# Asking for the recurrence's first modulation piece ahead of the second gate weights and the second group's forget and query weights

**Trace summary.** The page is one execution under the profiler, slowest core; times in us unless marked ns, Lnnn a source line. Parts: engine busy times, 40 slices in busy tenths (PEclk is TensorE's granted clock), DMA queues, the critical chain, the costliest instruction groups (busy, mean ns, idle before and its releaser), DMA issues.

```text
span 2056.2 us, 33037 instructions; the slowest of 8 cores (2029.7 to 2056.2 us)
## 1 busy us (share of the span) xinstructions
PE 1818.1 (88%) x12185; PEld 975.2 (47%) x12356; DVE 849.4 (41%) x1431; ACT 606.3 (29%) x1264; POOL 363.3 (18%) x498
## 2 busy tenths in 40 slices
PE   0117999999999988999898989999999999999997
PEld 0115666565656544566344434444444444444443
DVE  2007665487788834566588400100010100033067
ACT  2006543366566644566135400000000000000000
POOL 2131200121211122211012122222122211111100
PEclk9998999999999998999999999999999999999999
DMA  9999663668868288985979299768666654876765
GB/s 184 155 143 249 110 98 71 84 88 125 100 112 119 25 99 92 107 115 82 254 192 181 46 147 128 104 81 112 94 82 82 82 78 72 169 163 108 129 190 200
DMA packets 279005, 249.42 MB, mean 121 GB/s; under 512 B 10720, under 2 KB 261056, under 8 KB 273472
## 3 DMA queue, kind: packets, MB, share of 16 engines
q0 software_dynamic: 257664, 167.80, 63.2%
q1 hardware_dynamic: 21184, 79.50, 11.4%
HBM read 391.91 MB, written 23.12 MB: 202 GB/s over the span
## 4 chain that ended last, share of the span: by engine, by line
PE 74%; DMA 11%; DVE 5%; issue 4%; ACT 3%; POOL 2%; another core or an unknown queue 1%; DVEq 0%; ACTq 0%; POOLq 0%
PE pp_S L1236 14%; PE pp_ps L1236 14%; PE pp_ps L776 9%; PE pp_ps L780 8%; DMA sb_slot<-w_ada 7%; PE pp_S L1251 6%; PE pp_H L1251 5%; PE pp_ps L1251 4%; DMA sb_adaR<-w_ada 2%; PE pp_S L776 2%; PE pp_H L958 2%; DMA sb_adaX<-w_ada 2%; PE pp_S L780 2%; PE pp_ps L1147 2%; PE pp_S L942 2%
## 5 line engine op out<-in xcount | busy, mean ns | idle before, releaser
L1236 PE MATMUL pp_S<-sb_h2T,sb_slot 128*128 128x512 bf16 x1378 | 314.4, 383 | 9.2 <-ACT sb_h2T L1295 7.4
L1236 PE MATMUL pp_ps<-sb_h2T,sb_slot 128*128 128x512 bf16 x1376 | 309.0, 379 | 1.7
L1236 PEld LDWEIGHTS pp_S<-sb_h2T,sb_slot 128*128 128x128 bf16 x1408 | 138.2, 99 | 175.3 <-issue 14.9
L1236 PEld LDWEIGHTS pp_ps<-sb_h2T,sb_slot 128*128 128x128 bf16 x1408 | 137.0, 98 | 163.8
L439 POOL DMA_DIRECT2D sb_slot<-w_f x176 | 130.6, 777 | 441.8 <-PE pp_ps L1236 412.8
L2141 DVE TENSOR_TENSOR sb_actT<-sb_sgb,pp_S 128x512 bf16<-128x512 f32 x44 | 30.2, 687 | 271.2 <-PE pp_S L1236 257.8
L2141 DVE TENSOR_TENSOR sb_actT<-sb_sgb,pp_ps 128x512 bf16<-128x512 f32 x44 | 30.2, 687 | 261.6 <-PE pp_ps L1236 255.4
L793 PE MATMUL pp_H<-sb_c_act,sb_slot 128*128 128x1 bf16 x512 | 14.8, 165 | 138.2 <-DMA sb_slot<-w_ada 138.2
L776 PE MATMUL pp_ps<-sb_hT,sb_half 128*128 128x512 bf16 x564 | 134.1, 381 | 1.6 <-issue 0.2
L780 PE MATMUL pp_ps<-sb_half,sb_hT 128*128 128x256 bf16 x1088 | 131.0, 275 | 0.0
L1251 PE MATMUL pp_S<-sb_ringE,sb_actT 128*128 128x512 bf16 x520 | 129.0, 379 | 0.6
(11 more groups left out here) (215 smaller groups left out, 2567.2 us busy)
## 6 DMA issues: line engine op xcount, KB each, us to landing
sb_slot<-w_f POOLq DMA_DIRECT2D x176, 256.0 KB, 8.5
sb_slot<-w_ada POOLq DMA_DIRECT2D x64, 512.0 KB, 15.2
sb_ringE<-w_f POOLq DMA_DIRECT2D x44, 512.0 KB, 7.4
sb_xb<-xs SPq DMA_DIRECT2D x16, 1024.0 KB, 12.8
sb_slot<-w_in POOLq DMA_DIRECT2D x64, 256.0 KB, 15.5
sb_half<-w_in POOLq DMA_DIRECT2D x64, 256.0 KB, 15.5
sb_slot<-w_o POOLq DMA_DIRECT2D x20, 512.0 KB, 13.1
sb_adaR<-w_ada POOLq DMA_DIRECT2D x32, 256.0 KB, 6.8
```

The lines of the kernel that those rows point to most:

```text
L1236: mm = pe.matmul(ps[b_ + part], slot16[i][:, kc, part * 256 + c0:part * 256 + c0 + 128], h2T[:, kc, th_ * 512:(th_ + 1) * 512], start=kc = ...
```

**Timings so far.**

| | us |
|---|---|
| median of 3 runs | 2074.45 (2059.10 to 2237.83) |
| profiled execution, span | 2056.2 |
| spans of the eight cores | 2029.7 to 2056.2 |
| TensorE busy with matmuls | 1818.1 (88%) |
| VectorE busy | 849.4 (41%) |
| ScalarE busy | 606.3 (29%) |
| GpSimd busy | 363.3 (18%) |

**Task.**

```python
def reference(x, c, w_ada, b_ada, w_in, rel_bias, attn_norm_g, lb_logits, gnorm_g, w_o, ...):
    c_act = jax.nn.silu(c)                                  # (4, 2048)
    mod = c_act @ w_ada[layer] + b_ada[layer]               # (4, 6 * 2048)
    shift1, scale1, gate1, shift2, scale2, gate2 = [m[:, None, :] for m in jnp.split(mod, 6, axis=-1)]
    h = _layernorm(x) * (1.0 + scale1) + shift1
    mix = _token_mixer(h, ...)      # attention heads and HGRN2 heads, then @ w_o
    x = _layernorm(ALPHA * x + gate1 * mix, ln1_g[layer], ln1_b[layer])
    h = _layernorm(x) * (1.0 + scale2) + shift2
    x = _layernorm(ALPHA * x + gate2 * _swiglu(h, w_ffn_in[layer], w_ffn_out[layer]), ...)

def _token_mixer(h, w_in, ...):
    proj = h @ w_in
    q_a, k_a, v_a, q_b, f_b, i_b, g_b = jnp.split(proj, splits, axis=-1)
    o_b = _hgrn2(heads_b(q_b), heads_b(f_b), heads_b(i_b), lower_bound)
    o_b = _rmsnorm(o_b, gnorm_gain).reshape(B, T, REC_WIDTH)
    o_b = o_b * jax.nn.silu(g_b.astype(jnp.float32))
```

**Patch.**

`load_m(0)` is asked for directly behind `load_g(0)`, ahead of `load_g(1)` (4 requests) and `load_fq(1)` (8 requests). Its own wait, for the last attention product, goes with it, and now stands ahead of those two.

```diff
@@ -545,9 +545,9 @@
         load_ada(15)
         load_fq(0)
         load_g(0)
+        load_m(0)
         load_g(1)
         load_fq(1)
-        load_m(0)
         load_m(1)
         load_fq(2)
         load_g(2)
```

**Predicted.** TensorE was taken to bound the stage; 18 + 1.5 - 2 - 4, given as 13 to 16 us (0.7%) on a fastest run of 2059.1 and a median of 2074.45 us, led to 2052 us, between 2034 and 2070.

**Outcome.** New time over old: 0.9944, so faster.

The changed kernel took 2046.61 us (median of 20 runs, lowest 2036.33); the kernel before, run beside it, 2059.75 us (20 runs, lowest 2045.96). The ratio is 0.9944, with a 95% interval of 0.9922 to 0.9966: 0.6% faster, about 11.5 us (7 to 16). The ratio leaves out runs in which one half of the chip ran at a lower clock; the medians hold them.

The account below looks back on a forecast made before the run.

Parts of the forecast that it names:

- the removed wait: Unit M of step 0: TensorE's 18.1 us pause for the first modulation piece goes, or all but 0 to 4 us.
- the step on what is given back: Step 2: the same bytes must come in a shorter stretch, 2 to 6 us of new waiting at the third piece.
- the credit for the clock: Behind step 0's pause: the next 15 matmuls, slow at 5.23 us against 3.4 for a like row, give some 1.5 us.
- The 2 us a request: Loads around step 0: 20 requests landed within about 40 us, some 2 us each, putting piece 0 at 756 to 762 us.
- The way to slower: Step 2: late weights stop it longer than the 18 us saved, say 25 us: 2081 us; slower by over 2%, chance 0.03.

**Why the prediction came out, and which of its steps failed.**

The forecast was a gain of 13 to 16 us, a time of 2052 us within 2034 to 2070. Measured were 2046.61 us and a gain of 11.5 us (7 to 16). Direction, the removed wait and rough size held; the step on what is given back did not, nor did the credit for the clock. The sum itself was written too tight: its terms, 18 + 1.5 - 2 - 4, make 13.5 us, and their own bounds (0 to 4 us left of the wait, 2 to 6 us given back) make 9.5 to 17.5, not 13 to 16. The time lies 5.4 us below the forecast because the three runs of the kernel before that it started from stood high: 2052 is about 14.5 us below the middle of 2059.1 and 2074.45 us, and the kernel before later had a median of 2059.75. The range of 36 us is more than twice the gain, so that the time fell into it says little about the mechanism.

**The cause, as forecast.** TensorE had finished all of step 0 but unit M, which needs piece 0 of the modulation weights, and stood still for that piece, asked for behind 16 other requests. That wait was 18.1 us in the mean of the cores before and 0.4 us after: it is the measured gain's source. The size was forecast as 18.1 us less 0 to 4, with piece 0 landing at 756 to 762 us just as TensorE comes to it; it lands 1.6 us ahead of TensorE in the mean. Twelve requests at 2 us each taken from in front of the piece would have brought it in 24 us sooner; it came 19.5 us sooner, still enough. Moving the piece ahead of only eight of the twelve, the forget and query weights, left 6.9 us of wait and gave a ratio of 0.9954 (0.9921 to 0.9986) against 0.9944 with all twelve, so as far as the times can tell these eight are enough.

**The failed step: where and how much is given back.** The prediction had the weights pushed back "in by 780 us, as the piece was", and new waiting of 2 to 6 us at the third piece. It left out the second piece. Once piece 0 is used 18 us sooner, piece 1 is asked for and needed sooner too, while the 12 requests of group 1 are still landing before it: they are all in 24.2 us after TensorE is ready for unit M of step 0 (mean of the cores), where the prediction had 18. Piece 1 takes 25.0 to 33.6 us from its last request to its landing, against 6.6 to 8.4 before, and unit M of step 1 waits 8.7 us in the mean; the third piece's wait grows only from 0.5 to 1.7 us. So 17.7 us are won at step 0 and 9.9 us given back behind it, 7.8 us of waits fewer in the traces. The forecast gave back 2 to 6 us, and at another piece.

**Why it is given back.** Between 762 and 780 us the DMA share of the core stayed at 1.21, and it was 1.46 during the new wait; before, it had dropped to 0.50 after the old one. The pause at step 0 had let the transfers catch up with TensorE, and without it they are behind at the next use.

The landings can be counted from the moment at which TensorE is ready for unit M of step 0. From there piece 2 had landed after 63.5 us with the change. With group 2's forget and query weights held back until piece 1 was used, it had landed after 61.5 us, the wait for piece 1 fell to 1.8 us and that for piece 2 rose to 6.4; with 1 MB of gate weights moved behind piece 1, it had landed after 63.3 us and the waits were 1.6 and 8.5. In these three orders of the same requests the three waits sum to 10.8, 9.4 and 11.0 us: what TensorE is spared at piece 1 it waits at piece 2. With piece 1's 1 MB left out altogether piece 2 had landed after 52.7 us and the waits fell to 2.1 us. The order is not quite without effect in the traces: with the piece ahead of eight requests only, the same bytes had landed after 55.9 us and the waits summed to 6.9, for a reason that stays open, and with no gain over the change in the measured time.

The 2 us a request that served for piece 0 fit here as well: with the change, 40 requests, 10 MB, go from the first gate weights to the end of piece 2, and they take from 21.6 us ahead of that moment to 63.5 us behind it, 2.1 us each.

**The clock term.** The prediction credited 1.5 us because the matmuls behind the old pause ran slow (granted clock 0.57 of full during it, 0.85 behind it; the two levels are 1.2 and 2.4 GHz). Step 1, from one unit M to the next without the wait, took 27.0 us before and 25.2 us after in the mean of the cores, so 1.8 us are won there. But the new pause at step 1 takes them back: the clock is 0.75 during it and 0.80 behind it, 16 matmuls take 6.40 us where the like row behind unit M of step 0 takes 3.61, and step 2 took 27.9 us instead of 26.3, step 3 26.5 instead of 26.2. Over the three steps the credit came to nothing. The Trainium skill, "TensorE: Matmul & The Clock Gate", section "What's actually happening", says that the array runs at half rate by default and that activity lifts this; the trace agrees: the slow rows told of here stand behind a pause.

**The way to slower**, that step 2 stands still for its weights for longer than the 18 us saved, did not come: its units met no wait for their weights on any core, and unit M of step 2 waited 5.1 us at most.

**What is not settled.** The profiled executions give 7.3 us for the stage and the timed runs 11.5 us with an interval from 7 to 16, which holds both. In the traces the 7.8 us of waits saved, less 0.3 us of a new wait at unit M of step 4, account for the 7.3 us; what the timed gain has above that, if anything, is not accounted for. For the kernel with group 2's weights held back the two do not meet: a stage 9.0 us shorter than before in its trace, and a ratio of 1.0012 (0.9975 to 1.0048). Without piece 1's load the stage was another 11.3 us shorter than with the change and the ratio 0.9940, not clearly below 0.9944. One trace of each kernel does not tell whether its waits were typical.

**What to carry to other kernels.**

A wait for a transfer that was asked for last can be cleared by asking for it sooner, at the price per request read from the stretch (here 2 us). Then follow the same buffer to its next two uses: everything behind the cleared wait comes sooner too. Here the DMA share was 1.22 during the pause and 0.50 behind it, and with the pause gone 9.9 of 17.7 us came back in the traces. In two of three further orders of the same requests the wait only moved to the next piece; leaving 1 MB out cut the waits in the trace from 10.8 to 2.1 us, though the time hardly moved.

**What the runs showed of the hardware.**

- In these kernels a load was slowed by requests made behind it. With the 8 requests for group 2's forget and query weights made 14 us behind piece 1 of the modulation weights, the last of that piece's 64 landings (16 for each of its four requests) came 34.2 us after TensorE was ready for unit M of step 0, and 5.3 us after the first seven eighths of them; with those requests held back it was 27.8 us, and 2.5 us. The later requests also overtook it: on the eight cores 23 to 100 of their 128 landings came before piece 1's last. The Trainium skill, "DMA: Bandwidth & Descriptors", section "Two DMAs through the same engine are not ordered", says that within one queue of one engine descriptors start in order, and that nothing orders DMAs across the 16 engines. By that, engines that are further on could already be at group 2's weights while others still bring the piece; no run here shows single engines.
- The DMA share does not tell how much is moved: 153 GB/s, as this profile counts it, stood at a share of 1.22 (before, core 2, 762 to 780 us), 124 at 1.21 (after, core 5, the same stretch) and 151 at 1.46 (after, core 5, 780 to 795 us).
